# Second-half expert gathers with down and up row as one run of 8 KB

## What was changed

For units 16 to 31 (the second half) the down and up rows of an expert lie side by side in a third table, and one gather of 128 runs of 8 KB, in stacked order, brings both. There are 256 such gathers in place of 512, in eleven buffers of 8 KB (three in arena space that the late stages' weights leave, eight made of the sixteen 4 KB places). As the down rows now come in stacked order, a dot needs the token's row on each of the four blocks of 32 partitions: a new late stage makes four such copies per tile, by matmuls with the identity. Gates are copied into stacked order ahead of time; gelu works on four dots, and DVE makes four coefficients and their four diagonals in two instructions. Each later tile sums into banks of its own. The first half works as before. The core of the diff:

```diff
+            self.h_rep = [[view(at, D) for at in places] for places in ((20992, 22016, 23040, 24064), (6144, 9216, 16896, 17920))]
...
+def repeated_rows_stage(k, t, hf, ctx, lead):
+    nc, bank = k.nc, hf.bank
...
+    jobs = [(a, q, side) for a in range(HT) for q in range(4) for side in range(2)]
+
+    def tensor(pe):
+        for n, (a, q, side) in enumerate(jobs):
+            yield lead + n
+            if n >= 6:
+                pe.wait_ge(copied.sem, n - 5)
+            at = a * P + STRIP * q
+            for j in range(4):
+                strip = hf.mixT[:, 4 * side + j, at:at + STRIP]
+                for x in range(4):
+                    out = bank[n % 6][x * STRIP:(x + 1) * STRIP, j * P:(j + 1) * P]
+                    last = pe.matmul(out, strip, k.const("ident"), start=True, stop=True)
+            last.then_inc(repeated, 1)
...
+    def scalar(act):
+        yield lead
+        act.wait_ge(t.routed.sem, HT * RH)
+        for n, (a, q, side) in enumerate(jobs):
+            yield lead + n + 1
+            act.wait_ge(repeated, n + 1)
+            post(act, act.activation(hf.h_rep[a][q][:, side * 512:(side + 1) * 512], bank[n % 6][:], ACT.Copy), copied)
...
+def beat(u, s):
+    return (RK * u + s) * 5 // 4
...
+    WIDE = HT * RH
...
+        wide = [cut(t.arena, 2 * D * n, 2 * D) for n in range(3)]
+        for c in [12, 14, 0, 2, 4, 6, 8, 10]:
+            at = c - (GR - 4 * SLOTS)
+            wide.append(cut(t.arena, 10752 + D * c, 2 * D) if at < 0 else
+                        k.ring[query_chunks[1 + at // 4] % SLOTS][:, 2 * (at % 4):2 * (at % 4) + 4, :].rearrange("p a b -> p (a b)"))
         spent = k.xT[:, :, 0:H2]
+        diag4 = [spent[:, g // 2, (g % 2) * 4 * STRIP:(g % 2 + 1) * 4 * STRIP].rearrange("p (r c) -> p r c", r=4) for g in range(QUADS)]
...
         order = [("down", 0, s) for s in range(RK)]
-        for u in range(N):
+        for u in range(WIDE):
             for g in range(QUADS):
                 quad = range(4 * g, 4 * g + 4)
-                if u + 1 < N:
+                if u + 1 < WIDE:
                     order += [("down", u + 1, s) for s in quad]
+                elif g == 2:
+                    order += [("both", WIDE, s) for s in range(3)]
                 order += [("up", u, s) for s in quad]
+        order += [("both", u, s) for u in range(WIDE, N) for s in range(RK) if u > WIDE or s >= 3]
...
-                rows = experts[:, i, j:j + 1] if kind == "down" else t.stacked[:, u % STACKS, s:s + 1]
+                if kind == "down":
+                    j = h * RK + turns[s]
+                    rows = experts[:, i, j:j + 1]
+                else:
+                    rows = t.stacked[:, u % STACKS, s:s + 1]
+                table = d["peer_experts_2"] if kind == "both" else d[f"peer_expert_{kind}_2"]
                 pool.indirect_dma_start(
-                    out=slot[seat[n]], out_offset=None, in_=d[f"peer_expert_{kind}_2"],
+                    out=space(n), out_offset=None, in_=table,
                     in_offset=bass.IndirectOffsetOnAxis(ap=rows, axis=0),
-                ).then_inc(here[seat[n]], 16)
+                ).then_inc(here[landing[n]], 16)
...
-                row = arrived(dve, ("down", u, s))
-                if u >= 2 and s == 0:
+                if u >= WIDE:
+                    row, at = arrived(dve, ("both", u, s))[:, 0:D], s
+                    tokens = halves[1].h_rep[i - HT][s % 4]
+                else:
+                    row, at = arrived(dve, ("down", u, s)), turns[s]
+                    tokens = halves[0].h_row[:, i, :]
...
+            def weigh_quad(u, g):
+                n = (u - WIDE) * QUADS + g
+                mine = slice(4 * g, 4 * g + 4)
+                if g == 0:
+                    dve.wait_ge(gates_stacked.sem, u - WIDE + 1)
+                dve.wait_ge(gelued.sem, 2 * WIDE + n + 1)
+                dve.wait_ge(summed, (u - 1) * QUADS + g + 1)
+                v(dve.tensor_tensor(coef_stacked[u % 2][:, mine], dots[:, u % 2, mine], t.stacked_gates[:, u % 2, mine], ALU.mult))
+                shape = [P, 4, STRIP]
+                post(dve, dve.tensor_tensor(diag4[g], bc(k.const("ident32"), 1, shape), bc(coef_stacked[u % 2][:, mine], 2, shape),
+                                            ALU.mult), quad_diag_ok)
...
                 for s in range(RK):
                     dot(u, s)
...
+                    if u >= WIDE and s % 4 == 3:
+                        weigh_quad(u, s // 4)
...
+            for u in range(WIDE, N):
+                for g in range(QUADS):
+                    mine = dots[:, u % 2, 4 * g:4 * g + 4]
+                    act.wait_ge(dotted.sem, u * RK + 4 * (g + 1))
+                    post(act, act.activation(mine, mine, ACT.Gelu), gelued)
+                    if g == 1 and u + 1 < N:
+                        stack_gates(u + 1)
...
-                    rows = [arrived(pe, ("up", u, 4 * g + q)) for q in range(4)]
-                    pe.wait_ge(diag_ok.sem, u * RK + 4 * g + 4)
+                    if u < WIDE:
+                        rows = [arrived(pe, ("up", u, 4 * g + q)) for q in range(4)]
+                        pe.wait_ge(diag_ok.sem, u * RK + 4 * g + 4)
+                    else:
+                        rows = [arrived(pe, ("both", u, 4 * g + q))[:, D:2 * D] for q in range(4)]
+                        pe.wait_ge(quad_diag_ok.sem, (u - WIDE) * QUADS + g + 1)
...
+        lead = max(0, beat(HT * RH - 2, 4) - sum(stage.ticks for stage in late))
+        late.append(repeated_rows_stage(k, t, second, ctx, lead))
...
+    out["peer_experts_2"] = np.concatenate([out["peer_expert_down_2"], out["peer_expert_up_2"]], axis=1)
```

More of the change, by code:

```diff
@@ L1708, in __init__ @@
             self.osq, self.junk = view(22016, HT, 512), view(23040, HT, 512)
-            self.h_row = view(20992, HT, D)
+            self.h_rep = [[view(at, D) for at in places] for places in ((20992, 22016, 23040, 24064), (6144, 9216, 16896, 17920))]
             queries = view(23040, RH, H2)
@@ L2812, in rows_stage @@
     copied = [Signal(ctx, nc, f"rows_back_{x}_{tag}") for x in ("even", "odd")]
-    jobs = [(src, dst, a, side) for src, dst in ((k.xT[:, :, hf.tok], hf.bounce), (hf.mixT, hf.h_row))
-            for a in range(HT) for side in range(2)]
+    jobs = [(k.xT[:, :, hf.tok], hf.bounce, a, side) for a in range(HT) for side in range(2)]
     def tensor(pe):
@@ L2846, in rows_stage @@
     return Stage(6, tensor=tensor, vector=vector, scalar=scalar, sync=sync)
+def repeated_rows_stage(k, t, hf, ctx, lead):
+    nc, bank = k.nc, hf.bank
+    repeated = ctx.enter_context(nc.semaphore("rows_repeated"))
+    copied = Signal(ctx, nc, "repeated_rows_in")
+    jobs = [(a, q, side) for a in range(HT) for q in range(4) for side in range(2)]
[11 more added lines that the diff above has]
+            last.then_inc(repeated, 1)
+        yield lead + len(jobs) + 1
+        pe.wait_ge(copied.sem, len(jobs))
+    def scalar(act):
[5 more added lines that the diff above has]
+            post(act, act.activation(hf.h_rep[a][q][:, side * 512:(side + 1) * 512], bank[n % 6][:], ACT.Copy), copied)
+    return Stage(lead + len(jobs) + 2, tensor=tensor, scalar=scalar)
 def early_query_stage(k, t, hf, ctx, plan, load):
@@ L3065, in query_stage, with expert_stage @@
     return Stage(45, tensor=tensor, vector=vector, scalar=scalar, sync=sync)
-def expert_stage(k, t, halves, late, query_chunks, late_in):
+def beat(u, s):
+    return (RK * u + s) * 5 // 4
+def expert_stage(k, t, halves, late, query_chunks, late_in, late_ring):
     nc, d = k.nc, k.dram
@@ L3091, in expert_stage @@
         ctop, cpos, part, part_f, picked, gsum = t.ctop, t.cpos, t.part, t.part_f, t.picked, t.gsum
-        here = [ctx.enter_context(nc.semaphore(f"expert_row_in{s}")) for s in range(GR)]
+        here = [ctx.enter_context(nc.semaphore(f"expert_row_in{s}")) for s in range(GR + 3)]
         routed = t.routed
@@ L3101, in expert_stage @@
         coef_moved = Signal(ctx, nc, "unit_coefs_stacked")
+        quad_diag_ok = Signal(ctx, nc, "quad_diagonals_ready")
+        gates_normed = Signal(ctx, nc, "unit_gates_normed")
+        gates_stacked = Signal(ctx, nc, "unit_gates_stacked")
+        sums = [k.bank[0:2], k.bank[0:2], k.bank[2:4], k.bank[4:6]]
         summed = ctx.enter_context(nc.semaphore("expert_rows_summed"))
@@ L3110, in expert_stage @@
         N = len(units)
-        def h_row(i):
-            return halves[i // HT].h_row[:, i % HT, :]
         def scores(i):
@@ L3123, in finish_tick @@
             return beat(RH * (i + 1) + 1, 3)
-        def beat(u, s):
-            return (RK * u + s) * 5 // 4
         turns = [4 * x + 2 * n + g for n in range(2) for g in range(2) for x in range(4)]
@@ L3135, in expert_stage, with space @@
         order = [("down", 0, s) for s in range(RK)]
-        for u in range(N):
+        for u in range(WIDE):
             for g in range(QUADS):
                 quad = range(4 * g, 4 * g + 4)
-                if u + 1 < N:
```

(127 more changed lines are left out.)

## The program it belongs to

```python
top_s, pos = lax.top_k(cand_s, PEER_TOPK)
experts = jnp.take_along_axis(cand_i, pos, axis=-1)
gates = jax.nn.softmax(top_s, axis=-1)
u = expert_down[experts]
vv = expert_up[experts]
act = jax.nn.gelu(jnp.einsum("thkd,td->thk", u, hb, preferred_element_type=jnp.float32),
                  approximate=False)
return jnp.einsum("thk,thkd->td", (gates * act).astype(vv.dtype), vv)
```

## The kernel as it stood

| | us |
|---|---|
| median of three runs | 3001.72 |
| lowest, highest | 2991.16, 3006.66 |
| the profiled execution, its own time | 3021.47 |
| its span | 3019.7 |

### Its profile

The page is one execution under the profiler, slowest core; times in us unless marked ns, Lnnn a source line. Parts: engine busy times, 40 slices in busy tenths (PEclk is TensorE's granted clock), DMA queues, the critical chain, the costliest instruction groups (busy, mean ns, idle before and its releaser), DMA issues.

```text
span 3019.7 us, 28602 instructions
## 1 busy us (share of the span) xinstructions
PE 2092.5 (69%) x8890; PEld 1194.0 (40%) x8890; DVE 1664.3 (55%) x3607; ACT 1085.2 (36%) x3232; POOL 1228.9 (41%) x1091
## 2 busy tenths in 40 slices
PE   7999799999888999878987756685232323222333
PEld 3444444455577678867453444453000000000000
DVE  2059723355524324435687787866666666666652
ACT  2021502267711332124446535446333333333332
POOL 0000000033300000002566656767777777877775
PEclk8999999999999999989997778897555555555666
DMA  7213122122265342035999878999999999999998
GB/s 304 73 67 156 58 84 82 58 71 78 77 231 199 142 167 88 26 114 190 348 407 326 297 264 309 410 412 373 363 359 373 362 355 369 339 372 345 359 371 322
DMA packets 192071, 732.23 MB, mean 242 GB/s; under 512 B 21760, under 2 KB 47760, under 8 KB 179632
## 3 DMA queue, kind: packets, MB, share of 16 engines
q0 software_dynamic: 147456, 536.94, 47.8%
q1 hardware_dynamic: 44176, 192.57, 17.0%
q10 hardware_dynamic: 288, 0.90, 0.1%
HBM read 722.92 MB, written 7.42 MB: 242 GB/s over the span
## 4 chain that ended last, share of the span: by engine, by line
POOL 26%; issue 10%; PE 7%; DVE 5%; DMA 4%; another core or an unknown queue 1%; ACT 1%; POOLq 0%; DVEq 0%; SPq 0%; ACTq 0%
POOL ring L3177 20%; POOL second_arena L3177 6%; DMA ring<-in_peer_expert_up,experts_stacked 3%; PE bank L495 3%; PE bank L493 2%; PE bank L3387 1%; DMA ring<-in_weights 1%; DVE ring L3254 1%; DVE second_arena L3254 1%; ACT xT L3338 0%; DVE band_top L2216 0%; DMA second_arena<-in_peer_expert_up,experts_stacked 0%; PE bank L2490 0%; PE bank L2488 0%
## 5 line engine op out<-in xcount | busy, mean ns | idle before, releaser
L3387 PE MATMUL bank<-ring,xT 128*32 128x512 f32 x1936 | 388.4, 942 | 691.9 <-DMA ring<-in_peer_expert_up,experts_stacked 609.4
L3177 POOL DMA_INDIRECT ring<-in_peer_expert_up,experts_stacked x484 | 573.9, 1186 | 202.8 <-issue 138.5
L3177 POOL DMA_INDIRECT second_arena<-in_peer_expert_down,experts x244 | 268.2, 1099 | 521.9 <-DVE experts L3236 414.6
L3387 PEld LDWEIGHTS bank<-ring,xT 128*32 128x32 f32 x1936 | 76.0, 147 | 973.3 <-issue 972.6
L3254 DVE CUSTOM_DVE_ANT_0 ring<-ring,second_arena 128x1024 f32<-128x1024 f32 x268 | 328.8, 1227 | 225.6 <-issue 130.3
L3338 ACT ACTIVATE xT<-expert_coefs 32x2 f32<-32x2 f32 x1024 | 207.8, 203 | 563.4 <-issue 337.9
L495 PE MATMUL bank<-hT,ring 128*128 128x512 f32 (+2 forms) x1168 | 399.7, 504 | 9.9 <-DMA ring<-in_weights 5.4
L3254 DVE CUSTOM_DVE_ANT_0 second_arena<-second_arena 128x1024 f32<-128x1024 f32 x244 | 300.6, 1232 | 142.1 <-DMA second_arena<-in_peer_expert_down,experts 111.2
L3177 POOL DMA_INDIRECT ring<-in_peer_expert_down,experts x268 | 278.1, 1038 | 146.8 <-issue 77.0
L1416 POOL TENSOR_TENSOR xs_skip<-xs_rows,rows 128x512 f32<-128x512 f32 x16 | 24.7, 1546 | 706.2 <-ACT xs_rows L1294 617.2
L495 PEld LDWEIGHTS bank<-hT,ring 128*128 128x128 f32 (+1 forms) x1168 | 222.0, 191 | 190.1 <-issue 169.3
(11 more groups left out here) (524 smaller groups left out, 3211.1 us busy)
## 6 DMA issues: line engine op xcount, KB each, us to landing
ring<-in_weights SPq DMA_DIRECT2D x66, 2048.0 KB, 7.8
ring<-in_weights SPq DMA_DIRECT2D x14, 1024.0 KB
second_arena<-in_weights SPq DMA_DIRECT2D x12, 1024.0 KB
decay<-acum_scratch SPq DMA_DIRECT2D x16, 512.0 KB
ring<-in_peer_expert_up,experts_stacked POOLq DMA_INDIRECT x484
ring<-in_peer_expert_down,experts POOLq DMA_INDIRECT x268
second_arena<-in_peer_expert_down,experts POOLq DMA_INDIRECT x244
x_rows<-in_x SPq DMA_DIRECT2D x1, 2048.0 KB, 11.9
```

The source lines that it names most:

```text
L3177: pool.indirect_dma_start(out=slot[seat[n]], out_offset=None, in_=d[f"peer_expert_{kind}_2"], in_offset=bass.IndirectOffsetOnAxis(ap=rows, ...
L3387: last = pe.matmul(k.bank[half][blocks(q), :], diag[(u * RK + 4 * g + q) % DR], rows[q][:, half * 512:(half + 1) * 512], start=(h == 0 and ...
```

## On the chip

New time over old: 0.9706, so faster.

| | before | after |
|---|---|---|
| median us | 3004.19 | 2910.32 |
| lowest, highest us | 2991.16, 3010.57 | 2906.05, 2916.51 |
| profiled execution, us | 3021.47 | 2916.51 |
| busy us PE, DVE, ACT, POOL | 2092.5, 1664.3, 1085.2, 1228.9 | 2110.2, 1689.7, 991.0, 933.8 |

The medians differ by 94 us (3.1%). The ratio of the two is 0.9706, 95% interval 0.9676 to 0.9736, which is 88 us, 79 to 97.

What follows compares the result with a forecast made beforehand. The prediction took the DMA engines to become the only bound of the second half's gather stream. From 3001.7 us it took 58 us off the stream and added 6 us for turn and tail: 2950 us, range 2910 to 2995.

Steps and rivals of the forecast that it cites:

- the stream of gathers: Second half: 512 gathers of about 755 us become 256 of 1 MB; 58 us less, between 25 and 94.
- Long runs: Second half's gathers: 8 KB runs were expected to get a bit over half of the 94 us ceiling, 58 us.
- The step that failed: Second half's stream: with bytes staying at 268 MB, the DMA engines, busy 0.96 at 352 GB/s, become the only bound.
- the least gain: Floor for the second half's stream: only the idle 0.03 to 0.04 of DMA share is filled, about 25 us.
- The ceiling of the sum: Second half's stream reaches the 406 GB/s of a quiet stretch; 268 MB then take 661 us, 94 us less.
- The turn and the tail: Later start of wide buffers between halves, and longer work after the last landing; together 6 us lost, an estimate.
- The small instructions: Those saved on ACT and DVE, and the 16 copies making repeated rows, are off the path; no time counted.
- The rival: Buffers wait for dot-to-matmul chain; too few gathers in flight lose 1.5 us at each of 64 quads: 3040 us; slower 0.08.

## Afterwards

### Why the prediction was right in its direction and short in its size

The forecast was 2950 us, 2910 to 2995; measured were 2910.3 us. The direction was right, and that the time lies inside the range, by 0.3 us, is luck. The forecast took 58 us off the stream of gathers and 52 us off the whole; measured were 103 us off the stream in the two profiled executions and 94 us between the medians (88 us by the ratio of 0.9706).

**What made the kernel faster.** POOL issues the gathers, each dot is one long DVE instruction with two inputs in SBUF, and the stream is the second half's gathers, 268 MB. In the second half of the expert stage the kernel before was held by the pace at which POOL issued gathers, and that pace was set by DVE. An undisturbed issue took 0.94 us plus a gap of 0.30 us, but an issue that overlapped one of DVE's dots took 1.34 us on average, so 512 issues needed 748 us, 1.46 us each, and the stream ran at about 359 GB/s. Undisturbed they would have needed 512 x 1.24 = 637 us (an estimate). The change needs 256 issues for the same bytes. POOL then ran ahead of the DMA engines (it waited 283 us of 600 for buffers, and a gather landed 14.9 us after its issue), and the DMA engines ran at 414 to 421 GB/s. That took 103 us out of the stream in the profiled pair.

**The number that shows it.** With nothing changed in the kernel before but the dots of the second half, which read 64 values of the row instead of 1024, the same 512 gathers of 4 KB runs went at 409 GB/s and the kernel took 2920.6 us, 77 us less. POOL's issues were back at 0.94 us. The other way round, a second tiny gather of 16 values after each gather of the changed kernel, with the 8 KB runs left as they were, gave 51 us back (2961.8 us): a tiny issue cost POOL 1.04 us, and POOL again hardly waited for a buffer (2.4 us in 500).

The Trainium skill, SBUF — State Buffer, section "Who interferes with whom", says that a DVE instruction with two SBUF inputs contends with a GpSimd instruction that reads SBUF, because its second input comes through a read interface that both share. The dot is such an instruction and the gather reads its indices from SBUF; that an issue under a dot ended only 0.8 us after the dot's end agrees. By which port the two meet no run here shows.

**Long runs.** The forecast named two things that go, half of POOL's issues and half of the runs, and spoke of what 8 KB runs get without pricing the two apart. Measured, the length of a run is the smaller part: with the dots short and the rows fetched as two gathers of 4 KB runs, in the changed form of everything else, the stream reached 408 GB/s and the kernel took 2928.2 us, 18 us more than with 8 KB runs and whole dots. The 268 MB at 409 and at 420 GB/s differ by 17 us, which is the same. These 18 us are a bound for the length of a run, as the number of gathers differs too. That the two rows lie side by side in HBM brought nothing: fetched one after the other from neighbouring places by two gathers of 4 KB runs, with whole dots, the kernel took 2996.4 us, as before the change (2998.0 us in the same comparison), and from two separate tables 2987.2 us.

**The step that failed** is the reading of what bounds the kernel. The prediction saw that POOL had nearly no wait but the 0.3 us gap between issues, and that the DMA engines were busy at 0.96, and sized the gain by the second alone: at the least the idle 0.03 to 0.04 filled, at the most the rate of a quiet stretch. With the POOL-paced stream the DMA share was 0.96 at 352 GB/s, and with the short dots it was 1.03 at 409: a share of 0.96 hid a rate 16% higher, not 4%. So the 25 us that it gave as the least gain, from filling the idle share, came out of a wrong rule, and the 58 us that it chose between 25 and 94 lean on it; the stream term should have been 103 us. POOL's row had the answer: an engine that waits 1.5 us in 600 for a buffer is ahead of nothing, and 0.94 to 1.4 us for the same instruction is a spread that needs a cause.

**The ceiling of the sum** was 406 GB/s, from ten quiet microseconds at the end of the kernel before. In that stretch DVE was not busy at all and the issues followed each other at 0.94 us, so it showed 4 KB runs without the hold-up, and what the next bound was. The 8 KB runs passed it, at 420, by 3%.

**The turn and the tail**, the start of the wide buffers between the two halves and what follows the last gather, were put at 6 us together. The turn cost nothing that shows: the stream was at 415 GB/s from 2240 to 2260 us, at the first 8 KB gathers. The tail from the last issue to the end grew by 10.5 us (15.9 to 26.4 us): about six gathers of 1 MB are in the queue when the last is issued, and the coefficients, diagonals and matmuls of the last quad follow its landing.

**The small instructions.** That the repeated rows, the coefficients by four and ACT's saved work are off the path held: with all of them kept, but the rows gathered as two gathers of 4 KB runs, the kernel took 2987.2 us, a ratio of 0.9968 to the kernel before (0.9944 to 0.9991). These parts bring about 11 us, 3 to 17 by the interval.

**The rival** was that eleven buffers leave too few gathers in flight, with 3040 us. It did not come: some six gathers were in flight, and the DMA share was 1.01. POOL's 283 us of waiting for TensorE is not that rival; it is what a stream looks like that is held by the DMA engines.

The sum: 103 us from the stream less 10.5 us for the tail is 93 us, and the medians differ by 94 us. The two profiled executions differ by 105 us; the other 12 us lie ahead of the stream, where the kernel before with short dots in the second half, its first half untouched, was earlier still (its 513th issue at 2231.6 us), so they are spread between executions. With such spread it is partly chance that 93 and 94 meet so closely.

### What to carry to other kernels

When a stream of gathers and its issuing engine both look full, ask which one waits for the other: buffers waited for and a long time from issue to landing mean that the DMA engines are the limit; no wait and a spread in the length of the same issue mean, as in this case, that the issues are, and a DMA share near 1 does not contradict that. Then fewer and larger issues pay more than the bytes say, and so does taking long two-input DVE instructions away from under them. A stretch where the other engines rest shows the rate that comes free.

### What the runs showed of the hardware

- A gather costs POOL nearly the same whatever it brings: 0.94 us for 128 rows of 4 KB or of 8 KB, 0.89 us for 64 rows of 8 KB, 0.85 us for 16 single values, where no dot is in the way.
- The DMA share of the engines is no linear measure of their rate: 0.96 at 352 GB/s, 1.03 at 409 GB/s, both with 4 KB runs.
- Gathers of 8 KB runs onto 64 partitions at a time moved 256 GB/s at a DMA share of 1.02 where those onto 128 partitions moved 417; the kernel took 3303 us (3225 to 3439) instead of 2910, though POOL waited for buffers 142 us of 400. The Trainium skill, SBUF — State Buffer, section "Door 1: The DMA port swizzle", says that partitions 0 to 63 reach only eight of the sixteen DMA ports of SBUF, and those above the other eight; the drop agrees with that in kind, while 256 GB/s is above the 218 GB/s that it gives for eight ports. Several such gathers were in flight at once (issues 2.1 us apart on average, landings after 21 to 27 us); how far the two halves' data moved at the same time no run here shows.
